# A two-layer recurrent decoder step: streams that yield at self waits, three residual buffers, layer 1 stages one place later, weights cast ahead

**Profile.** How to read it: one execution, slowest core, us unless ns; L and a number is a source line. 1 busy time by engine, 2 the same in 40 slices (tenths; PEclk the granted TensorE clock), 3 DMA queues, 4 the chain that set the end, 5 groups by cost and what they waited for, 6 DMA issues and landing times.

```text
span 2408.1 us, 38385 instructions; the slowest of 8 cores (2361.9 to 2408.1 us)
## 1 busy us (share of the span) xinstructions
PE 1957.3 (81%) x11356; PEld 1030.7 (43%) x11356; DVE 1533.0 (64%) x3139; ACT 990.4 (41%) x1767; POOL 229.2 (10%) x253
## 2 busy tenths in 40 slices
PE   2633689777999699969997999799799977889877
PEld 0311334333344344434443444355444436655455
DVE  4883677873445756773658676745777765565854
ACT  3321432334422453346344534645342473462433
POOL 2011746540000000000000000000000000000000
PEclk9766899898788899989999999899899998999989
DMA  9997334859447899964663343575266667767675
GB/s 189 217 148 154 102 108 131 183 113 237 162 166 179 232 201 217 239 189 139 216 217 109 135 164 132 187 243 209 97 227 224 240 197 241 248 204 235 233 239 189
DMA packets 130628, 451.07 MB, mean 187 GB/s; under 512 B 50432, under 2 KB 70016, under 8 KB 83584
## 3 DMA queue, kind: packets, MB, share of 16 engines
q1 hardware_dynamic: 118224, 385.72, 47.4%
q0 software_dynamic: 12208, 62.90, 17.8%
HBM read 426.02 MB, written 90.70 MB: 215 GB/s over the span
## 4 chain that ended last, share of the span: by engine, by line
PE 52%; DVE 20%; DMA 13%; issue 9%; ACT 4%; SPq 2%; DVEq 1%; ACTq 0%; POOLq 0%
PE pd L552 20%; PE pd L816 15%; PE pm L619 5%; PE pm L552 4%; DVE FR L1398 3%; DMA wb<-wD 2%; DMA wM<-wb 2%; DMA h<-xT 2%; DMA wD<-wf 2%; DMA wD<-wb 1%; DVE FR L1585 1%; PE pn L564 1%; DVE hnM L1504 1%; DVE tD L1398 1%; SPq L2227 1%
## 5 line engine op out<-in xcount | busy, mean ns | idle before, releaser
L552 PE MATMUL pd<-hnD,wD 128*128 128x512 bf16 (+2 forms) x3040 | 614.7, 357 | 33.0 <-ACT rr L1259 12.6
L816 PE MATMUL pd<-hid,wD 128*128 128x512 bf16 (+2 forms) x2560 | 516.2, 358 | 13.2 <-DMA wD<-wb 6.0
L552 PEld LDWEIGHTS pd<-hnD,wD 128*128 128x128 bf16 x3040 | 297.9, 100 | 309.8 <-issue 98.9
L816 PEld LDWEIGHTS pd<-hid,wD 128*128 128x128 bf16 x2560 | 253.7, 100 | 242.7 <-issue 63.3
L1259 ACT ACTIVATE rr<-pd 128x512 bf16<-128x512 f32 (+2 forms) x320 | 167.3, 531 | 263.9 <-PE pd L552 212.1
L552 PE MATMUL pm<-hnM,wM 128*128 128x512 bf16 (+2 forms) x1120 | 232.6, 363 | 36.9 <-DVE hnM L1504 14.5
L619 PE MATMUL pm<-wM,hnM 128*128 128x512 bf16 x816 | 199.7, 395 | 71.2 <-DMA wM<-wf 48.7
L1398 DVE TENSOR_TENSOR tD<-pd,rsD 128x512 f32<-128x512 f32 (+2 forms) x240 | 146.3, 612 | 139.0 <-PE pd L816 109.8
L1242 ACT ACTIVATE sqD<-h 128x512 bf16<-128x512 f32 (+2 forms) x200 | 113.4, 569 | 272.1 <-DVE h L1402 156.4
L1398 DVE TENSOR_TENSOR hid<-rr 128x512 bf16<-128x512 bf16 (+2 forms) x160 | 67.6, 423 | 175.9 <-ACT rr L1259 175.7
L552 PEld LDWEIGHTS pm<-hnM,wM 128*128 128x128 bf16 x1120 | 111.5, 101 | 148.8 <-issue 62.4
(11 more groups left out here) (311 smaller groups left out, 2581.9 us busy)
## 6 DMA issues: line engine op xcount, KB each, us to landing
wD<-wb SPq DMA_DIRECT2D x168, 1024.0 KB, 6.0
wM<-wb SPq DMA_DIRECT2D x82, 1024.0 KB, 7.3
wD<-wf POOLq DMA_DIRECT2D x32, 1024.0 KB, 14.6
wb<-wD SPq DMA_DIRECT2D x32, 1024.0 KB, 13.0
wM<-wf POOLq DMA_DIRECT2D x13, 1024.0 KB, 26.5
wb<-wM SPq DMA_DIRECT2D x13, 1024.0 KB, 32.1
wb<-wf POOLq DMA_DIRECT2D x8, 1024.0 KB, 47.8
FR<-xT SPq DMA_DIRECT2D x6, 1024.0 KB, 18.2
```

Source lines behind the costliest of these rows:

```text
L552: mm = pe.matmul(ps[0:m, 0:n], w[:, k, o:o + m], src[:, k, so:so + n], start=(k == 0), stop=(k == nk - 1))
L816: mm = pe.matmul(ps[:, 0:n], w[:, k, :], hid[:, k, 0:n], start=(k == 0), stop=(k == 15))
```

**Starting point.**

| what | value |
|---|---|
| time, median of 3 runs | 2431.1 us (2419.73 to 2463.65) |
| the profiled execution's own time | 2409.67 us |
| its span, slowest core | 2408.1 us (cores 2361.9 to 2408.1) |
| PE (TensorE matmul) busy | 1957.3 us, 81% |
| DVE (VectorE) busy | 1533.0 us, 64% |
| ACT (ScalarE) busy | 990.4 us, 41% |
| POOL (GpSimd) busy | 229.2 us, 10% |
| bytes moved by DMA | 451.07 MB, mean 187 GB/s |

**Computes.**

```python
def trunk(x, p, pos, ab_state, cd_state, prm):
    h = x
    for i in range(DEPTH):            # DEPTH = 2, D_MODEL = 1024
        hn = rmsnorm(h, prm['norm_mix'][i])
        if i % 2 == 0:                # mLSTM (4 heads) and retention (4 heads), z = hn @ w_in_ab
            out, *st = ab_mixer(hn, pos, conv_s[j], C_s[j], n_s[j], m_s[j], ret_s[j], ...)
        else:                         # HGRN2 (4 heads) and S5 (32 groups, 64 complex states), z = hn @ w_in_cd
            out, *st = cd_mixer(hn, lb_all[i], hgrn_s[j], s5r_s[j], s5i_s[j], ...)
        h = h + out                   # out has its own 1024 x 1024 projection
        hn = rmsnorm(h, prm['norm_ff'][i])
        h = h + jnp.matmul(jnp.square(jax.nn.relu(jnp.matmul(hn, prm['w_ff1'][i]))), prm['w_ff2'][i])   # D_FF = 4096
        gate = jax.nn.sigmoid(jnp.matmul(rmsnorm(h, prm['norm_ple'][i]), prm['w_ple_gate'][i]))
        h = h + gate * jnp.matmul(p[i], prm['w_ple_proj'][i])
    y = rmsnorm(h, prm['norm_final'])
```

**Change tried.** The layer 1 places of block 0 move back by one, to (0,0) (1,0) (2,0) (0,1) (1,1) (3,0) (2,1) (4,0) (3,1) (4,1); three residual buffers (512, 512 and 384 tokens) take the place of two, and block 2 now has 384 tokens and block 3 has 512. The inputs of blocks 0, 2 and 4 land in the residual buffer itself and are no longer loaded twice. Three mixer slots of block 0 (`m` 3, 4, 5) go through ring D, whose first loads are issued at the start; twelve slots instead of eight are cast ahead, on a lane of their own, each issued behind a given matmul group. `own()` now waits for the last instruction of the lane's own last turn alone, through the class `Turn`, and nearly every self wait stands behind a `yield`, so that other lanes may issue there. All strings of `ORDER` are new.

```diff
--- before.py
+++ after.py
-SBS = [(0, 512, False), (512, 512, False), (1024, 512, False), (1536, 384, False), (1920, 128, True)]
+SBS = [(0, 512, False), (512, 512, False), (1024, 384, False), (1408, 512, False), (1920, 128, True)]
...
-EARLY = range(RING["D"], RING["D"] + 8)
+AHEAD0 = (('f2', 0, 5), ('f2', 0, 7), ('pg', 0, 0), ('pg', 0, 1))
+AHEAD1 = (('f1', 1, 1), ('f1', 1, 3), ('f2', 1, 1), ('f2', 1, 3), ('f1', 1, 5), ('f1', 1, 7), ('f2', 1, 5), ('f2', 1, 7))
+LENT = (("m", 3), ("m", 4), ("m", 5))
 ENDN = (64, 48, 16)
+FLOW = [(0, 0), (1, 0), (2, 0), (0, 1), (1, 1), (3, 0), (2, 1), (4, 0), (3, 1), (4, 1)]
...
-LANES = "DMQHefbc"
+LANES = "DMQHefbck"
...
+class Turn:
+
+    def __init__(self, count):
+        self.count, self.last, self.lane, self.base, self.first = count, {}, None, -1, None
+
+    def begin(self, x):
+        if self.first is None:
+            self.first = self.count.n
+        self.lane, self.base = x, self.count.n
+
+    def end(self):
+        if self.count.n > self.base:
+            self.last[self.lane] = self.count.n
+
+    def own(self):
+        if self.lane is None or self.count.n > self.base:
+            return self.count.n
+        return self.last.get(self.lane, self.first)
 
...
-    out += [(("rq", b, c), 3.4 * f, (("m", 4 + c // 4),)) for c in range(8)]
+    for c in range(8):
+        out += [(("rq", b, c), 3.4 * f, (("m", 4 + c // 4),))]
+        if b == 0 and c < len(AHEAD0):
+            out += [(("pc", AHEAD0[c], "rq", b, c), 0.0, ())]
     out += heads(b, "r", ("m", 6), ("m", 7))
...
+            k = 4 * hf + j // 4
+            if (b, L) == (1, 0) and j % 4 == 3 and k < len(AHEAD1):
+                out += [(("pc", AHEAD1[k], "f1", b, L, hf, j), 0.0, ())]
...
-        if b + 2 < NB:
-            out += [(("hx", b + 2), 0.0, ())]
+        if b == 0:
+            out += [(("hx", 3), 0.0, ())]
...
+def ring_of(lane, name, b):
+    return "D" if b == 0 and name in LENT else lane
+
+
+def cast_ahead(name, b):
+    return b == 0 and name in AHEAD0 + AHEAD1
+
+
+def written(name, b):
+    return b == 0 and name[0] != "s5" and not cast_ahead(name, b)
+
+
 def schedule():
 
-    order_d = [(0, 0), (1, 0), (0, 1), (2, 0), (1, 1), (3, 0), (2, 1), (4, 0), (3, 1), (4, 1)]
-    order_m = [(0, 0), (1, 0), (0, 1), (2, 0), (1, 1), (3, 0), (2, 1), (4, 0), (3, 1), (4, 1)]
     flat = []
...
+            X = ring_of(lane, name, step[1])
...
-            if x[0] == "M" and len(early) > 0:
-                steps += [("pc", early.pop(0)) for _ in range(min(2, len(early)))]
-        if step == ("mp", 0, 7):
-            steps += [("ld", "D", i) for i in range(RING["D"])]
...
+    steps += [("ld", "D", i) for i in range(RING["D"])]
...
-        h = [sb_("h%d" % i, [128, 8, TM]) for i in range(2)]
+        h = [sb_("h%d" % i, [128, 8, n]) for i, n in enumerate((512, 512, 384))]
...
+        def xin(b):
+            return xf if b in (1, 3) else h[b % 3]
...
+            turn = Turn(A)
+
             def own():
-                act.wait_ge(*A.own())
+                n = turn.own()
+                if n > 0:
+                    act.wait_ge(A.sem, n)
...
                 tt(t, bankD("f2", b, L, hf_, c)[:, 0:n], rsD[:, 0:n], ALU.mult)
                 mark(V, "free", "D", "f2", b, L, hf_, c)
-                ott(hc, hc, t, ALU.add)
+                yield
+                own()
+                tt(hc, hc, t, ALU.add)
                 mark(V, "free", "tD", "f2", b, L, hf_, c)
                 if hf_ == 1:
                     mark(V, "h", b, L, "p", c)
+                    yield
                     normed(b, L, "p", c)
...
-                elif b > 1:
-                    yield
-                    sp.wait_ge(*at("Y", b - 2, 3))
-                    sp.wait_ge(*at("ze", b - 2))
+                elif b == 3:
+                    yield
+                    sp.wait_ge(*at("Y", 1, 3))
+                    sp.wait_ge(*at("ze", 1))
+                elif b == 4:
+                    for k in range(4):
+                        yield
+                        sp.wait_ge(*at("y_out", 1, k))
                 for i in range(2):
-                    sp.dma_start(out=xf[:, 4 * i:4 * i + 4, 0:NT], in_=D["xT"][512 * i:512 * i + 512, tok0:tok0 + NT].rearrange("(c p) t -> p c t", p=128)).then_inc(*x_in[i].up())
-                    mark(x_in[i], "x", b, i)
+                    sp.dma_start(out=xin(b)[:, 4 * i:4 * i + 4, 0:NT], in_=D["xT"][512 * i:512 * i + 512, tok0:tok0 + NT].rearrange("(c p) t -> p c t", p=128)).then_inc(*x_in[b % 3][i].up())
...
-            def pc(i):
-                name, b = seq["D"][i]
+            def pc(name, *pace):
                 n = SLOTS[name]
-                pool.dma_start(out=wb[ROW[name]][:, 0:n], in_=D["wf"][ROW[name]][:, 0:n]).then_inc(*early_cast[i % 2].up())
-                mark(early_cast[i % 2], "wo", "D", i)
+                pool.wait_ge(*at(*pace))
+                pool.dma_start(out=wb[ROW[name]][:, 0:n], in_=D["wf"][ROW[name]][:, 0:n]).then_inc(*early_cast[name].up())
+                mark(early_cast[name], "wo", *where[(name, 0)])
 
...
             for x in turns("pool"):
+                turn.begin(x)
                 next(lane[x])
+                turn.end()
```

More of the change, by code:

```diff
@@ L286, in schedule @@
     current = {}
-    for pos, (X, step, used) in enumerate(flat):
+    for pos, (lane, step, used) in enumerate(flat):
         for name in used:
+            X = ring_of(lane, name, step[1])
             k = current.get(name)
@@ L294, in schedule @@
                 begun[(X, i)] = pos
-            last[(X, current[name][0])] = pos
+            last[(ring_of(lane, name, step[1]), current[name][0])] = pos
     after = {}
@@ L299, in schedule @@
             after.setdefault(pos, []).append((X, i + RING[X]))
-    steps = [("hx", 0)]
+    steps = []
     steps += [("ld", "M", i) for i in range(RING["M"])]
-    before, early = {}, list(EARLY)
+    steps += [("ld", "D", i) for i in range(RING["D"])]
+    before = {}
     for (X, i), pos in begun.items():
-        if seq[X][i][1] == 0 and seq[X][i][0][0] != "s5" and not (X == "D" and i in EARLY):
+        if written(*seq[X][i]):
             before.setdefault(pos, []).append((X, i))
@@ L1268, in f1 @@
                     yield
-                    rstd(b, L, "f")
+                    yield from rstd(b, L, "f")
             def pl(b, L, c):
@@ L1273, in pl @@
                 if c == 0:
-                    rstd(b, L, "p")
+                    yield from rstd(b, L, "p")
                 yield
@@ L1320, in run @@
                 elif kind == "mr":
-                    mr(*a)
+                    yield from mr(*a)
                 elif kind == "gt1":
-                    gt1(*a)
+                    yield from gt1(*a)
                 elif kind == "gt2":
@@ L1342, in run @@
                 elif kind == "en1":
-                    en1(*a)
+                    yield from en1(*a)
                 elif kind == "en2":
@@ L1368, in run @@
                 elif kind == "nf":
-                    rstd(a[0], 1, "y")
+                    yield from rstd(a[0], 1, "y")
                 elif kind == "qp":
@@ L1392, in dve_program @@
             live = {}
+            turn = Turn(V)
             def own():
-                dve.wait_ge(*V.own())
+                n = turn.own()
+                if n > 0:
+                    dve.wait_ge(V.sem, n)
             def tt(out, a, b, op):
@@ L1451, in qp @@
                     dve.wait_ge(*at("th_cos"))
-                    wrap(t6, th, 0.0)
+                    dve.tensor_scalar(t6, th, 0.0, I2P, ALU.add, ALU.mult).then_inc(*V.up())
+                    yield
+                    own()
+                    dve.tensor_scalar(t6, t6, RC, None, ALU.add).then_inc(*V.up())
+                    yield
+                    own()
+                    dve.tensor_scalar(t6, t6, -RC, None, ALU.add).then_inc(*V.up())
+                    yield
+                    own()
+                    dve.scalar_tensor_tensor(t6, t6, -2 * PI, th, ALU.mult, ALU.add).then_inc(*V.up())
+                    yield
+                    own()
+                    dve.tensor_scalar(t6, t6, -PI - 0.0 + 4e-6, PI - 0.0 - 4e-6, ALU.max, ALU.min).then_inc(*V.up())
                     mark(V, "th_s")
@@ L1458, in qp @@
                     tt(t5, t5, t7, ALU.mult)
+                    yield
                     own()
                     dve.tensor_scalar(t4, t4, -1.0, None, ALU.add).then_inc(*V.up())
-                    ott(t6, are, are, ALU.mult)
-                    ott(t7, aim, aim, ALU.mult)
-                    ott(t6, t6, t7, ALU.add)
+                    yield
+                    own()
+                    tt(t6, are, are, ALU.mult)
+                    yield
+                    own()
+                    tt(t7, aim, aim, ALU.mult)
+                    yield
+                    own()
+                    tt(t6, t6, t7, ALU.add)
+                    yield
                     own()
                     dve.reciprocal(t6, t6).then_inc(*V.up())
```

(166 more changed lines are left out.)

265 lines of the change are left out of this document (175 added, 90 removed).

**After the run.** The kernel now needs 4.4% less time.

The changed kernel takes 2299.6 us against 2425.4 us for the kernel before (medians of 4 runs each). In some executions the cores of one half of the chip ran at a lower granted clock and the time was longer; they are in the two medians just given (without them: 2297.1 us against 2403.7 us on average), and every ratio, difference and later time here leaves them out. The ratio is 0.956, 95% interval 0.944 to 0.967, which is about 107 us. Measured again beside the later experiments the changed kernel took 2300.1 us against 2399.8 us, a ratio of 0.959 (0.954 to 0.964), about 100 us; the experiments are set against this pair.

The account below looks back on a forecast made before the run. The prediction took TensorE to set the time, busy 1957.3 of 2408.1 us, with the first stretch bound by weights. Savings of 40 + 20 + 20 = 80 us gave 2350 us, range 2275 to 2425 us.

Parts of the forecast that it names:

- of the 90.8 us behind VectorE's mixer chains I take a quarter, about 20 us: TensorE's waits for gated mixer outputs (60.4 us) and normalized inputs (30.4 us): yielding at self waits saves about 20 us.
- most of the 48.7 us should go: 40 us: First stretch, TensorE's wait for slots cast from f32: six mixer slots requested at the start and later-issued casts save 40 us.
- way to the other side: Casts and lent ring meet full DMA, block 0's dense part waits, finer turns cost VectorE: about 2440 us; slower by over 2%: 0.09.
- 20 us of the table step's wait: TensorE's single 24.4 us wait: block 0's later layer 1 mixer lets tables hide under another dense part, saving 20 us.
- denser stretches: The 600 to 1200 us stretch, TensorE 91% busy, ran at clock 0.91, so denser stretches need not gain more.
- Counted as zero: the block sizes: 512-token block 3 lengthens the last mixer's dense cover but puts a longer mixer beside block 4's short dense part: zero.

**Why the prediction was right in direction and too small in size.**

The forecast was 2350 us with a range of 2275 to 2425 us, out of 80 us of less idle time: 40 from the first weight loads, 20 from a table step that would hide under another dense part, and 20 from lanes that go on at self waits. Measured were 2299.6 us; the ratio of 0.956 stands for 107 us, from 2403.7 to 2297.1 us, while the forecast took its 80 us off 2431.1 us. The range and the direction held. Of the three terms, however, only the last is borne out, and it was taken about five times too small: 20 us against 97 us. The other two, 60 of the 80 us, gave no time by themselves, so that their sum fell inside the range is in part luck.

**The main cause.** The gain comes from the self waits (an engine waits on its own counter) together with the order of turns that was drawn up for them. A lane (a stream of work) that reads what its own engine wrote now waits only for its own last instruction, and another lane may issue meanwhile. With the new layout, the casts ahead and the new block sizes all kept, but no turn handed over at a self wait and each such wait on everything issued, the kernel took 2397.6 us against 2397.4 us for the kernel before: the gain was gone. With all turns left where they are and only the wait widened again to everything issued, it took 2356.5 us, against 2300.1 us for the changed kernel beside it. No instruction moves between these two, so 56 us are shown to come from the narrower wait by itself, which only has something to give because the finer turns put another lane's instruction in between. The other 41 us, up to 2397.6 us, are the lost places to interleave together with an order of turns that no longer fits the coarser turns; issuing the pieces so joined at the last of their turns instead of the first moved the time by 18 us, and these two shares were not told apart. Nor was it tried whether the self waits would gain as much on the old layout.

**How it works.** VectorE starts an instruction 0.08 us before the 0.69 us of the one ahead are over when there is nothing to wait for, and 0.11 us after them when it waits for that one: 0.18 to 0.19 us for each such self wait. In the trace of the kernel before, 1131 of VectorE's 3139 instructions start 0.06 to 0.15 us behind the end of the one ahead; with the wait widened it is 1133, and in the changed kernel 724. An estimate from these counts: 409 fewer, at 0.18 to 0.19 us each, are 74 to 78 us less of VectorE. The Trainium skill, "VectorE: DVE Perf Modes", section "The DRAIN you can't avoid", says that a chain of Vector copies took 13.88 us with a semaphore after each or only after the last; the section "Rules for kernel authors" of the same page advises to cut the number of operations and not of semaphores. Here the timelines show a cost of 0.18 to 0.19 us where the wait is on the instruction just ahead, and the measurement decides. The trace bears the estimate out in two other figures. Over the span, VectorE's time outside its busy time and its listed waits (span minus busy minus the sum of its waits) was 2408.1 - 1533.0 - 750.0 = 125 us before, 125 us without handing over, 126 us with the wide wait, and 2299.7 - 1504.7 - 711.6 = 83 us in the changed kernel. Its busy time, in which overlap counts once, fell as well, from 1537.9 us with the wide wait:

```profile
PE 1945.6 (83%) x11356; PEld 1021.6 (44%) x11356; DVE 1537.9 (66%) x3139; ACT 1003.3 (43%) x1774; POOL 230.7 (10%) x253
```

to 1502.6 us in the changed kernel beside it:

```profile
PE 1931.0 (84%) x11356; PEld 1019.3 (44%) x11356; DVE 1502.6 (65%) x3139; ACT 1001.8 (44%) x1774; POOL 230.2 (10%) x253
```

The two together, 43 and 35 us, are 78 us. The wait was widened on ScalarE too, but there the count went only from 252 to 231, and the time outside busy time and waits from 34 to 33 us, so of the two it is VectorE that pays.

VectorE sets the end only through TensorE's waits. The sum of TensorE's waits on VectorE and ScalarE was 358 us before, 378 us without handing over, 330 us with the wide wait and 279 us in the changed kernel. Those on DMA were 74, 58, 56 and 56 us, nearly the same in the three kernels with the new layout. How much of VectorE's saving reaches the end depends on the order of turns: with turns by one plain rule, the new self waits took the count from 1124 to 681, no smaller a saving, and the kernel only from 2426.2 to 2405.2 us.

**The failing step: "of the 90.8 us behind VectorE's mixer chains I take a quarter, about 20 us".** It took the self waits as a matter of two named waits of TensorE, for gated mixer outputs and for normalized inputs. The cost lies at dependent pairs all over VectorE's work, in dense chains, norms and mixers alike; all waits of TensorE on VectorE and ScalarE came to 358 us, not 90.8, and 279 us were left. The two named waits alone gave back 42 us (60.4 to 26.6 and 30.4 to 21.9), twice the 20 us. Without the self-wait turns the kernel loses 97 us.

**The step "most of the 48.7 us should go: 40 us".** The wait for cast mixer slots did fall, from 48.7 to 3.5 us, but the time did not follow. The same layout without handing over waits 4.4 us there and is as slow as the kernel before, idle for 229 us in the first 600 us against 228. What the loads freed there was taken by waits on the chains behind them, and later, in the changed kernel, a new wait of 37.4 us for dense slots came up. The forecast's way to the other side had the dense part of block 0 wait for its own slots as long as the mixer did before. A wait of nearly that size did appear, but 34.0 us of it lie in the dense part of block 1; block 0's had none in layer 0 and 11.3 us in layer 1; and the finer turns gave VectorE time back instead of costing it. The 50 us less idle time of the changed kernel before 600 us look like the forecast 40, but they are missing where no turn is handed over. With the turns handed over and the wait widened, most of them are there, at 600 - 409.88 = 190 us idle:

```profile
0.00:600.00 600.00, 409.88 (x1951) 194.19 (x1952) 445.40 (x841) 213.65 (x407) 210.21 (x217) 0.79 0.65 153
```

What the lent slots and the casts ahead are worth once the turns are there was not tried: they were not undone alone.

**The step "20 us of the table step's wait".** That wait was misread. The timeline of the kernel before begins with it:

```profile
24.38 1.11 PE L579 MATMUL pm<-sqM,onesb 128*128 128x512 bf16 x2 [24.38 <-DVE hid L1407]
```

It is TensorE's very first instruction, the first norm of block 0, and its 24.38 us run from the start of the kernel; the VectorE instruction named is only one that ended shortly beforehand, and the matmul does not read it. In the changed kernel this wait is still 23.3 us, so the 20 us did not come. Nor did the later layer 1 stages pay in another way: with strings drawn up by one rule, putting them back cost 1 us (2405.8 against 2405.2 us).

**What the forecast left out: the strings.** It counted the new turns as given. With the same changed code and strings (which lane takes the next turn on each engine) by a plain rule the kernel took 2405.2 us, no better than the 2397.4 us of the kernel before in its own strings, and the old code by that rule took 2427.7 us. Self waits were worth 21 us there, and 97 us in the strings that came with the change. Most of the gain needs both.

**What the forecast left out: shorter busy time.** Its sum holds idle time alone, and it did not expect more from denser stretches. TensorE's busy time fell by 26 us, from 1957.3 to 1931.0 us for the same 11356 matmuls. The granted clock went with it: 0.99 instead of 0.95 from 1200 to 1800 us, where TensorE was busy for 93% instead of 89% of the time. That the clock alone made the difference was not tried; before 600 us it was lower than before, 0.80 against 0.85.

**Counted as zero: the block sizes.** They were not undone alone. Together with the other parts of the layout they brought nothing that shows as long as no turn was handed over, 2397.6 against 2397.4 us.

**What to carry to other kernels.**

When several streams share an in-order engine, look at what a wait on the engine's own counter covers: let it wait for the stream's own last instruction, and put another stream's instruction between the two. Price it by the start-to-start times of dependent and independent pairs in the timeline, times the number of such pairs, and not by the few largest waits of the busiest engine. Here that gives 74 to 78 us of VectorE time; it says what the engine saves and not what the kernel gains, which was 97 us in one order of turns and 21 us in another, for a like number of pairs. An order of turns is part of such a change: judge the code and the order together, since either one alone may show nothing.

**What the runs showed of the hardware.**

On VectorE, a 128x512 instruction that has nothing to wait for starts 0.61 us after one of 0.69 us; behind a self wait on that one it starts 0.79 us after. A self wait on an instruction further back cost nothing that the timeline shows (it starts 0.08 to 0.09 us before the end of the instruction ahead), but one that named another stream's latest instruction cost the full price: 0.59 us from `hnD` to its successor, against 0.40 us. Of VectorE's 3139 instructions, 1131 started 0.06 to 0.15 us behind the end of the one ahead in the kernel before, and 724 in the changed kernel.

The wait that ends at TensorE's first instruction belongs to the start of the kernel, whatever instruction it is put down to: 24.4 us in the kernel before and 23.3 us in the changed one.
